# A four-layer decoder trunk: the opening runs on columns 0 to 511 alone, and the last norm has two sum banks

## The chip, the cores and the metric

The kernel runs on all 8 cores of one Trainium2 chip. Each core has TensorE (PE), VectorE (DVE), ScalarE (ACT), GpSimd (POOL) and SyncE (SP), and 16 DMA engines that serve the queues of SyncE (hardware_dynamic, q1) and of GpSimd (software_dynamic, q0). The metric is the device time of one execution on the slowest core, in microseconds. The cores don't talk to each other.

## The reference

Four layers of a hybrid decoder run over one prompt of 2048 tokens per core and 16 sample tokens per core (128 samples over 8 cores); D_MODEL is 1024, the branch width 512. Per layer:

```python
mod = jax.nn.silu(c) @ w_ada + b_ada
shift, scale, gate = jnp.split(mod[:, None, :], 3, axis=-1)
h = _rmsnorm(x, norm_g) * (1 + scale) + shift
p = h @ w_in                     # a_b a_c a_h a_g  b_u b_v b_g  c_x c_g  m_a m_b m_c
y_a = a_b * conv_out * silu(a_g)                 # width-3 conv of a_c * a_h
y_b = spatial_gate(gelu(b_u), layernorm(gelu(b_v))) * silu(b_g)
y_c = pooled(c_x) @ pool_w ... * silu(c_g)       # trailing means of 2, 4, 8, 16 tokens
merged = sum over a, b, c of sigmoid(m) * (y @ w_branch)
x = x + gate * (merged @ w_out)
```

At the end `y = _rmsnorm(x, final_g)`. The outputs are y of prompt and samples and the new states of each layer.

## The kernel before, in words

Activations lie transposed: features on the 128 partitions, in KC = 8 chunks (kc), tokens along the columns. xT holds x in f32, hT holds h in bf16. The prompt is worked in two halves (h = 0, 1) of 1024 columns; half 0 has two tiles of 512 columns (ti = 0, 1), half 1 three tiles (384, 384, 272 with the samples). A layer and a half make a unit: V projection, branch A, branch C, branch B, merge, output projection.

Weights lie in HBM as tiles of 128 x 4096 f32. GpSimd's queue loads them with a cast to bf16 into four slots, in the order in which `Plan` first uses them (L1476); a tile waits until the last reader of its slot's old tile is done. Every engine's program is written out by hand in one order, and `Plan` counts each kind of event, so that a wait is for a semaphore to reach a number. Two rings of PSUM banks matter here: `bank` (seven, bk0 to bk6) for the projections and `side` (one) for sums of squares and modulation products.

The opening (unit 0, half 0) differs from the other units. SyncE loads x of columns 0 to 511 (x_in0, 2 MB), cols, and x of columns 512 to 1023 in two pieces (L1499 to L1503). GpSimd asks for the first four tiles (two of w_ada with the scale part, CX, and one of w_ada) once x_in0 is there. ScalarE squares the chunks (L837), TensorE sums them over partitions with a matrix of ones (L591), ScalarE makes the factor by Ln and Exp (L854, L856), VectorE multiplies (L1165, "xh"), both make hT without the shift (L862, L1170). TensorE runs 16 warming matmuls (L608), then CX of both tiles, ada(0,0), and the CG gates (L573) with ada(0,1) between; the shift's part of the gates comes later through `bc` (L628). VectorE pools CX (L1142, L1150) and copies the gates to rawg (L1178); ScalarE applies SiLU to them (L885). Then hT with the shift, and V (L656) with the pooled products (L598), GELU of V on ScalarE (L906).

The end (last unit) runs `LAST_ORDER`, 32 output groups (t, j) over four column tiles of 384, 272, 256 and 128 columns (L809). VectorE adds each group to x (L1450), ScalarE squares it (L1005), TensorE sums it three groups later (L798) in the one `side` bank, `factor(t)` is Ln and Exp (L987, L989). The final product is made by ScalarE (times the gain, L997) and GpSimd (times the factor, L1491) for tiles 0, 1 and half of 2, by VectorE in one step for the rest (L1457). SyncE stores y (L1543) and at last the samples (ys, L1545).

Of the kernel before, what the change touches and what calls it, by code (L numbers as in the profile page):

```python
# [14 lines left out]
D = 1024  # L15
# [44 lines left out]
WARM = 16  # L60
# [15 lines left out]
def ada_places(l, h, nl):  # L76

    if l == 0 and h == 0:
        at = {"A": (0, 4), "M2": (0, 5), "M6": (1, 0), "M10": (1, 1)}
# [29 lines left out]
def on_gpsimd(t, kc):  # L109

    return t < 2 or (t == 2 and kc >= KC // 2)
# [7 lines left out]
class Plan:  # L119
# [4 lines left out]
    def __init__(self, nl):  # L124
        self.nl = nl
        self.total = {}
        self.at = {}
        self.taken = {ring: [] for ring in RINGS}
        self.place = {}
        self.freed = {}  # L130
        self.fill = {}
        self.fill_end = []
        self.steps()
# [31 lines left out]
    def steps(self):  # L165
        self.mark("scb")
        for ti in range(2):
            self.squares(0, 0, ti, range(KC))
            for kc in range(KC):
                if kc == 0:  # L170
                    self.take("side", "p_ms", (0, 0, ti), ("ln_first", ti))
                self.mark("p_sq", 0, 0, ti, kc)
            self.marks(("ln_first", "rstd_first"), ti)
        self.ada(0, 2)
        self.ada(0, 3)
        for ti in range(2):
            for kc in range(KC):
                self.mark("xh", ti, kc)
                self.mark("hp_dve" if kc < H_DVE else "hp_act", ti, kc)
        for g in range(4):  # L180
            self.pooled(0, 0, g)
        self.ada(0, 0)
        f = self.use("m", 0, 0, T_CG)
        for ti in range(2):
            for g in range(4):
                if ti and g == 2:
                    self.group("p_bc", (), ("bc",), (f,), ring="side")
                    self.mark("bc")
                k = (0, 0, g, ti)
                self.group("p_cg", k, ("cg_raw",) + k, (f,))  # L190
                self.mark("cg_raw", *k)
            if ti == 0:
                self.ada(0, 1)
        for ti in range(2):
            for g in range(4):
                self.mark("c_si", 0, 0, g, ti)
# [16 lines left out]
    def sum_of(self, l, h, ti, kcs, ring):  # L213
        for kc in kcs:
            if kc == 0:
                self.take(ring, "p_ms", (l, h, ti), ("ms", l, h, ti))
            self.mark("p_sq", l, h, ti, kc)

# [20 lines left out]
    def unit(self, l, h):  # L239
# [121 lines left out]
        if (l, h) != (self.nl - 1, 1):  # L361
# [6 lines left out]
            return  # L368
        for i, (t, j) in enumerate(LAST_ORDER):
            f = use("m", l, h, T_WO + j // 4)  # L370
            group("p_last", (t, j), ("x_last", t, j), (f,))
# [7 lines left out]
        for t in range(len(LAST_TILES)):  # L379
            for kc in range(KC):  # L380
                if on_gpsimd(t, kc):
                    mark("xg", t, kc)
                mark("fg" if on_gpsimd(t, kc) else "fy", 1, t, kc)

    def last_sum(self, t, j):
        if j == 0:
            self.take("side", "p_ms_last", (t,), ("ln_last", t))
        self.mark("p_sq_last", t, j)
# [4 lines left out]
class Prog:  # L393
# [99 lines left out]
    def alloc(self):  # L493
# [6 lines left out]
        for name in ("cols_in", "ident_in", "mask_in", "pw_in", "cc_in", "st_in", "x_in0", "x_in1", "x_in2", "x_in3", "x_in4", "x_in5", "ones_set", "c_tanh",  # L500
# [39 lines left out]
        self.cxf = [self.over("cxf%d" % i, [128, 16 + HALF], F32, "yA", 4 * (16 + HALF) * i) for i in range(2)]  # L540
# [20 lines left out]
    def pe(self, e):  # L561
# [40 lines left out]
        mean_square(0, 0, 1, range(KC), "side")  # L602
        e.wait_ge(*at("scb"))
        ada(0, 2)
        ada(0, 3)
        warm = self.rings["bank"][RINGS["bank"] - 1]
        for _ in range(WARM):
            e.matmul(warm[:, :].rearrange("p (a b) -> p a b", a=4), self.ones[:, :], self.ones[:, :].unsqueeze(1).broadcast_to([128, 4, 128]), start=True, stop=True)  # L608
        for g in range(4):
            w = slot("m", 0, 0, T_CX)  # L610
            e.wait_ge(*landed("m", 0, 0, T_CX))
            for ti, (c0, n, n_p) in enumerate(TILES[0]):
                if g == 0:
                    e.wait_ge(*at("hp_dve", ti, H_DVE - 1))
                    e.wait_ge(*at("hp_act", ti, KC - 1))
                bk = bank("p_cx", 0, 0, g, ti)
                project(bk[:, 0:n], lambda kc: w[:, (kc * 4 + g) * 128:(kc * 4 + g + 1) * 128], c0, n).then_inc(S["p_cx"], 1)
        ada(0, 0)
        w = slot("m", 0, 0, T_CG)
        e.wait_ge(*landed("m", 0, 0, T_CG))  # L620
        for ti, (c0, n, n_p) in enumerate(TILES[0]):
            for g in range(4):
                if ti and g == 2:
                    bk = bank("p_bc", ring="side")
                    e.wait_ge(*at("hf_dve", 0, 0))
                    for c in range(4):
                        for kc in range(KC):
                            ins = e.matmul(bk[:, c:c + 1], w[:, (c * 8 + kc) * 128:(c * 8 + kc + 1) * 128], self.shb[:, kc:kc + 1], start=kc == 0, stop=kc == KC - 1)  # L628
                    ins.then_inc(S["p_bc"], 1)
                bk = bank("p_cg", 0, 0, g, ti)  # L630
                project(bk[:, 0:n], lambda kc: w[:, (g * 8 + kc) * 128:(g * 8 + kc + 1) * 128], c0, n).then_inc(S["p_cg"], 1)
            if ti == 0:
                ada(0, 1)

        for l in range(nl):
            for h in range(2):
# [7 lines left out]
                for blk, rows, c0 in blocks_of(h):  # L644
# [46 lines left out]
                if (l, h) == (0, 1):  # L691
                    w = slot("m", l, h, T_CX)
# [101 lines left out]
        def last_sum(t, j):  # L794
            n = LAST_TILES[t][1]
            bk = bank("p_ms_last", t, ring="side") if j == 0 else got("side", "p_ms_last", t)
# [21 lines left out]
    def act(self, e):  # L818
# [9 lines left out]
        def square(l, h, ti, kc, ring="sq", kind="sq"):  # L828
            c0, n, n_p = TILES[h][ti]
            q = tile(ring, kind, l, h, ti, kc)  # L830
            if l:
                e.wait_ge(*at("xw", l - 1, h, kc, ti))
            elif (h, ti) == (0, 1):
                e.wait_ge(S["x_in1" if kc < 4 else "x_in5"], 16)
# [15 lines left out]
        for ti, (c0, n, n_p) in enumerate(TILES[0]):  # L850
# [7 lines left out]
        e.wait_ge(S["d_mod"], 1)  # L858
        for ti, (c0, n, n_p) in enumerate(TILES[0]):
            for kc in range(H_DVE, KC):  # L860
# [3 lines left out]
        for g in range(4):  # L864
            if g >= 2:
                e.wait_ge(*at("cxo", 0, 0, g - 2))
            for ti, (c0, n, n_p) in enumerate(TILES[0]):
                k = (0, 0, g, ti)
                e.wait_ge(*at("p_cx", *k))
                e.activation(out=self.cxf[g % 2][:, 16 + c0:16 + c0 + n], in_=got("bank", "p_cx", *k)[:, 0:n], func=AF.Copy).then_inc(S["cx"], 1)  # L870
        e.preload_act_table_set("silu_and_others")
# [791 lines left out]
```

## Time and profile before

| what | us |
|---|---|
| median of 3 runs | 2690.79 |
| lowest, highest | 2369.9, 2774.74 |
| profiled execution | 2369.88 |
| its span, slowest core (core 5) | 2367.9 |
| spans of the 8 cores | 2361.9 to 2367.9 |
| busy: TensorE | 2322.1 (98%) |
| busy: VectorE, ScalarE, GpSimd | 1624.6, 857.5, 117.9 |

Times in the trace are from the first instruction of a core. A timeline row is start, length, engine, line, operation, out<-in, shapes and count; in brackets the engine's idle time before it and what ended that. In the two ends of the span TensorE is not full: the first of 40 slices of the page has it at half, the last at seven tenths.

### The profile page before, as it was taken

The numbers are of one execution on the slowest core, as the hardware profiler recorded it, in microseconds if no ns is written. First come the engines' busy times: TensorE is split into PE (matmuls) and PEld (weight loads), VectorE is DVE, ScalarE is ACT, GpSimd is POOL, SyncE is SP. The second block draws the span as 40 slices with busy tenths as digits, with TensorE's granted clock in tenths as the row PEclk, the third lists the DMA queues.
The fourth block names the chain that finished last, engine by engine and source line by source line (L and its number), as shares of the span: only waits on it lengthen the run. The fifth ranks groups of instructions, "written<-read, shape, count | busy, mean of one in ns | idle before, by whom it ended". The sixth has DMA issues, their size and how long they took to land.

```text
span 2367.9 us, 44174 instructions; the slowest of 8 cores (2361.9 to 2367.9 us)
## 1 busy us (share of the span) xinstructions
PE 2322.1 (98%) x14324; PEld 1298.4 (55%) x14324; DVE 1624.6 (69%) x3296; ACT 857.5 (36%) x1606; POOL 117.9 (5%) x213
## 2 busy tenths in 40 slices
PE   5999999999999999999999999999999999999997
PEld 2444446666544445666654444566664444466665
DVE  4776676866767667776676667776676766768775
ACT  3433233433334323343233333343333433334334
POOL 0000000000000000000000000000000000000002
PEclk9999999999999999999999999999999999999999
DMA  9864555655455355564444546465453443545443
GB/s 182 149 148 84 99 111 97 98 92 90 90 90 90 72 94 96 84 111 89 83 79 88 91 74 121 71 91 99 90 90 72 73 73 71 106 77 74 79 94 115
DMA packets 54718, 223.50 MB, mean 94 GB/s; under 512 B 15008, under 2 KB 23072, under 8 KB 30944
## 3 DMA queue, kind: packets, MB, share of 16 engines
q0 software_dynamic: 27216, 194.52, 47.7%
q1 hardware_dynamic: 27280, 26.15, 3.8%
q8 instruction: 122, 2.00, 0.3%
q14 instruction: 100, 0.82, 0.1%
HBM read 405.14 MB, written 12.00 MB: 176 GB/s over the span
## 4 chain that ended last, share of the span: by engine, by line
PE 93%; DVE 3%; DMA 2%; issue 1%; ACT 1%; DVEq 0%; SPq 0%; ACTq 0%; POOLq 0%
PE bk L573 63%; PE bk L764 14%; PE bk L782 8%; PE bk L656 5%; DMA sb_xT<-xp 1%; PE bk L809 1%; PE side L582 1%; PE bk L598 1%; PE bk L727 1%; DMA sb_slot<-wa 0%; DVE sb_tmp L1142 0%; DVE sb_pm L1150 0%; DVE sb_xT L1165 0%; DVE sb_tmp L1043 0%; DVE sb_tmp L1372 0%
## 5 line engine op out<-in xcount | busy, mean ns | idle before, releaser
L573 PE MATMUL bk<-sb_hT,sb_slot 128*128 128x512 bf16 (+2 forms) x8960 | 1658.3, 338 | 2.7 <-DVE sb_tmp L1265 0.7
L573 PEld LDWEIGHTS bk<-sb_hT,sb_slot 128*128 128x128 bf16 x8960 | 872.5, 98 | 688.8 <-issue 8.5
L976 ACT ACTIVATE sb_tmp<-bk 128x512 f32<-128x512 f32 (+2 forms) x480 | 247.2, 515 | 696.0 <-PE bk L573 632.0
L1372 DVE SCALAR_TENSOR_TENSOR sb_tmp<-sb_tmp,bk 128x512 f32<-128x512 f32 (+2 forms) x480 | 277.6, 583 | 299.8 <-PE bk L764 259.7
L782 PE MATMUL bk<-sb_mg,sb_slot 128*128 128x512 bf16 (+2 forms) x1088 | 196.3, 343 | 0.0
L1476 POOL DMA_DIRECT2D sb_slot<-wm x160 | 85.3, 533 | 1928.2 <-PE bk L573 1430.2
L782 PEld LDWEIGHTS bk<-sb_mg,sb_slot 128*128 128x128 bf16 x1088 | 106.5, 98 | 88.7
L929 ACT ACTIVATE sb_tmp<-sb_zbuf,sb_colsT 128x512 f32<-128x512 f32 (+2 forms) x80 | 58.2, 728 | 234.0 <-DVE sb_zbuf L1256 234.0
L764 PE MATMUL bk<-sb_yC,sb_slot 128*128 128x384 bf16 (+2 forms) x640 | 137.8, 338 | 0.0
L764 PE MATMUL bk<-sb_yB,sb_slot 128*128 128x384 bf16 (+2 forms) x640 | 137.8, 338 | 0.0
L764 PE MATMUL bk<-sb_yA,sb_slot 128*128 128x384 bf16 (+2 forms) x640 | 137.8, 338 | 0.0
L842 ACT ACTIVATE sb_hT<-sb_tmp,sb_modT 128x384 bf16<-128x384 f32 (+2 forms) x144 | 87.3, 626 | 116.8 <-DVE sb_tmp L1076 116.8
L656 PE MATMUL bk<-sb_slot,sb_hT 128*128 128x512 bf16 (+1 forms) x544 | 120.2, 379 | 0.0
L1379 DVE TENSOR_TENSOR sb_mg<-sb_tmp,sb_tmp 128x512 bf16<-128x512 f32 (+2 forms) x160 | 94.3, 589 | 29.4 <-DVE sb_tmp L1372 29.4
L1379 DVE TENSOR_TENSOR sb_tmp<-sb_tmp,sb_tmp 128x512 f32<-128x512 f32 (+2 forms) x160 | 94.2, 589 | 17.4 <-DVE sb_tmp L1372 0.9
L1423 DVE SCALAR_TENSOR_TENSOR sb_xT<-bk,sb_modT,sb_xT 128x512 f32<-128x512 f32 (+2 forms) x136 | 88.8, 655 | 22.6 <-PE bk L782 21.9
L1260 DVE SCALAR_TENSOR_TENSOR sb_tmp<-sb_zbuf,sb_colsT,sb_tmp 128x512 f32<-128x512 f32 (+2 forms) x80 | 51.5, 644 | 61.6 <-ACT sb_tmp L929 61.4
L764 PEld LDWEIGHTS bk<-sb_yB,sb_slot 128*128 128x128 bf16 x640 | 62.6, 98 | 49.1
L764 PEld LDWEIGHTS bk<-sb_yC,sb_slot 128*128 128x128 bf16 x640 | 62.6, 98 | 49.1
L764 PEld LDWEIGHTS bk<-sb_yA,sb_slot 128*128 128x128 bf16 x640 | 62.6, 98 | 49.1
L656 PEld LDWEIGHTS bk<-sb_slot,sb_hT 128*128 128x128 bf16 (+1 forms) x544 | 52.6, 97 | 64.6 <-issue 2.1
L1076 DVE SCALAR_TENSOR_TENSOR sb_tmp<-sb_xT,sb_gsP,sb_rstd 128x384 f32<-128x384 f32 (+2 forms) x144 | 87.3, 625 | 0.0
(158 smaller groups left out, 1755.8 us busy)
## 6 DMA issues: line engine op xcount, KB each, us to landing
sb_slot<-wm POOLq DMA_DIRECT2D x160, 1024.0 KB, 9.0
sb_slot<-wa POOLq DMA_DIRECT2D x24, 1024.0 KB, 8.6
yp<-sb_xT SPq DMA_DIRECT2D x4, 1024.0 KB, 10.0
sb_xT<-xp SPq DMA_DIRECT2D x3, 1024.0 KB, 28.2
sb_xT<-xp SPq DMA_DIRECT2D x2, 1536.0 KB, 22.8
sb_xT<-xp SPq DMA_DIRECT2D x1, 2048.0 KB, 11.4
sb_lnv<-lnv SPq DMA_DIRECT2D x8, 256.0 KB, 10.1
yp<-sb_xT SPq DMA_DIRECT2D x4, 512.0 KB, 3.0
```

The lines of the kernel that those rows point to most:

```text
L573: ins = e.matmul(bk, weights(kc), self.hT[:, kc, c0:c0 + wd], start=kc == 0, stop=kc == KC - 1)
L656: ins = e.matmul(bk[0:rows, :], self.hT[:, kc, c0:c0 + rows], w[:, kc * 512:(kc + 1) * 512], start=kc == 0, stop=kc == KC - 1)
L764: ins = e.matmul(bk[:, 0:n], block(base + 8 + k4), self.yb[br][:, k4, c0:c0 + n], start=k4 == 0, stop=k4 == 3)
L782: ins = e.matmul(bk[:, 0:n], w[:, b * 128:(b + 1) * 128], self.mg[:, kc, c0:c0 + n], start=kc == 0, stop=kc == KC - 1)
L842: e.activation(out=self.hT[:, kc, c0:c0 + n_p], in_=got("tmp", "hx", l, h, ti, kc)[:, 0:n_p], func=AF.Identity, bias=self.modT[:, l % 2, k ...
L929: e.activation(out=acc[:, 0:n_p], in_=self.zbuf[m % 2][:, 2 + c0:2 + c0 + n_p], func=AF.Identity, bias=cb, scale=w2).then_inc(S["a_cv"], 1)
L976: e.activation(out=gt[:, 0:n], in_=got("bank", "p_gt", *k)[:, 0:n], func=AF.Tanh, scale=0.5).then_inc(S["gt"], 1)
L1076: e.scalar_tensor_tensor(out=t[:, 0:n_p], in0=self.xT[:, kc, x0:x0 + n_p], scalar=self.gsP[:, kc:kc + 1], in1=self.rstd[:, c0:c0 + n_p], o ...
L1372: e.scalar_tensor_tensor(out=gt[:, 0:n], in0=gt[:, 0:n], scalar=1.0, in1=got("bank", "p_br", *k)[:, 0:n], op0=ALU.add, op1=ALU.mult).then_ ...
L1379: e.tensor_tensor(out=o, in0=acc[:, 0:n], in1=gt[:, 0:n], op=ALU.add).then_inc(S["mg"], 1)
L1423: e.scalar_tensor_tensor(out=self.xT[:, j, x0:x0 + n_p], in0=bk[:, 0:n_p], scalar=self.modT[:, l % 2, 16 + j, 0:1], in1=self.xT[:, j, x0:x ...
L1476: e.dma_start(out=self.slots[f % NSLOT][:, :], in_=src).then_inc(self.w_in[f % NSLOT], 16)
```

## The change

Opening: x of columns 0 to 511 comes as six chunks (x_lo) and two (x_hi), and GpSimd asks for weights behind x_lo. x of columns 512 to 1023 is issued last, in four pieces (x_q0 to x_q3), behind SyncE's wait for the CX tile. CG is now the fourth tile. All engines first do columns 0 to 511; the later ones follow. CX of the later columns runs with kc outermost over four banks; all of their unshifted hT is made by ScalarE, and their gates go from the bank through SiLU without a copy. The pooling buffers are four instead of two. Warming matmuls are 12 instead of 16, behind the first hT piece. poolw is loaded in a first quarter and a rest.

End: the sums of tiles 1 and 3 use a bank of the ring of seven, those of 0 and 2 the side bank; the output groups use the other six. GpSimd makes 16 final products (tile 0, half of 1, half of 2) instead of 20; VectorE makes finals of tile 1 between the adds of tile 2, and half of tile 3 in one instruction. ys is stored behind tile 1.

```diff
-WARM = 16
+WARM = 12
+X_LO = 6
+FIRST_GATES = ((1, 0), (1, 1), (0, 0), (0, 1), (0, 2), (0, 3), (1, 2), (1, 3))
...
 def on_gpsimd(t, kc):
 
-    return t < 2 or (t == 2 and kc >= KC // 2)
+    return t == 0 or (t < 3 and kc < KC // 2)
+
+
+def finals_behind(t, j):
+
+    if t == 2 and j >= KC // 2:
+        return [(1, j)]
+    if (t, j) == (3, KC - 1):
+        return [(2, kc) for kc in range(KC // 2, KC)]
+    return []
...
+        e.wait_ge(*landed("m", 0, 0, T_CX))
+        e.wait_ge(*at("hp_dve", 0, H_DVE - 1))
+        e.wait_ge(*at("hp_act", 0, KC - 1))
         for g in range(4):
...
+            bk = bank("p_cx", 0, 0, g, 0)
+            project(bk[:, :], lambda kc: wx[:, (kc * 4 + g) * 128:(kc * 4 + g + 1) * 128], 0, 512).then_inc(S["p_cx"], 1)
+        mean_square(0, 0, 1, range(4), "side")
+        e.wait_ge(*landed("m", 0, 0, T_CG))
+        first_gate(0, 0)
+        first_gate(0, 1)
+        first_gate(0, 2)
+        mean_square(0, 0, 1, range(4, KC), "side")
+        first_gate(0, 3)
+        bks = [bank("p_cx", 0, 0, g, 1) for g in range(4)]
+        for kc in range(KC):
+            e.wait_ge(*at("hp_act", 1, kc))
+            for g in range(4):
+                ins = e.matmul(bks[g][:, :], wx[:, (kc * 4 + g) * 128:(kc * 4 + g + 1) * 128], self.hT[:, kc, 512:1024], start=kc == 0, stop=kc == KC - 1)
...
+        first_gate(1, 0)
         ada(0, 0)
...
+        ada(0, 1)
+        first_gate(1, 1)
...
+            ring = "bank" if t % 2 else "side"
+            bk = bank("p_ms_last", t, ring=ring) if j == 0 else got(ring, "p_ms_last", t)
...
             if k == ("a", 0, 2):
-                e.wait_ge(S["x_in0"], 16)
+                e.wait_ge(S["x_lo"], 16)
...
-        e.dma_start(out=self.xT[:, :, 0:512], in_=xp[:, :, 0:512]).then_inc(S["x_in0"], 16)
-        e.dma_start(out=self.colsT[:, :], in_=d["cols"][:, :]).then_inc(S["cols_in"], 16)
-        e.dma_start(out=self.xT[:, 0:4, 512:1024], in_=xp[:, 0:4, 512:1024]).then_inc(S["x_in1"], 16)
-        e.dma_start(out=self.xT[:, 4:8, 512:1024], in_=xp[:, 4:8, 512:1024]).then_inc(S["x_in5"], 16)
+        for name, q in (("x_lo", range(X_LO)), ("x_hi", range(X_LO, KC))):
+            e.dma_start(out=self.xT[:, q.start:q.stop, 0:512], in_=xp[:, q.start:q.stop, 0:512]).then_inc(S[name], 16)
+            if q.start:
+                e.dma_start(out=self.colsT[:, :], in_=d["cols"][:, :]).then_inc(S["cols_in"], 16)
+        e.wait_ge(*self.landed("m", 0, 0, T_CX))
+        for q in range(4):
+            e.dma_start(out=self.xT[:, 2 * q:2 * q + 2, 512:1024], in_=xp[:, 2 * q:2 * q + 2, 512:1024]).then_inc(S["x_q%d" % q], 16)
```

The first place is TensorE's order in the opening, from the warming matmuls on. Before (slots 87, 88 and 85 hold CX, ada(0,0) and CG; `side` rows are sums or modulation products):

```order
L608 MATMUL bk<-sb_ones 128x512 x16
L573 MATMUL bk<-sb_hT,sb_slot_87 128x512 [waits w_in2,hp_dve,hp_act]
L573 MATMUL bk<-sb_hT,sb_slot_87 128x512 x7
L573 MATMUL bk<-sb_hT,sb_slot_87 128x512 [waits hp_dve,hp_act]
L573 MATMUL bk<-sb_hT,sb_slot_87 128x512 x7
L573 MATMUL bk<-sb_hT,sb_slot_87 128x512 [waits w_in2]
L573 MATMUL bk<-sb_hT,sb_slot_87 128x512 x15
```

And now (slot 89 holds CX, slot 90 CG):

```order
L662 MATMUL bk<-sb_ones 128x512 [waits hp_dve]
L662 MATMUL bk<-sb_ones 128x512 x11
L619 MATMUL bk<-sb_hT,sb_slot_89 128x512 [waits w_in2,hp_dve,hp_act]
L619 MATMUL bk<-sb_hT,sb_slot_89 128x512 x31
L637 MATMUL side<-sb_sq_117,sb_ones 128x512 [waits mod,sq]
L637 MATMUL side<-sb_sq_118,sb_ones 128x512 [waits sq]
L637 MATMUL side<-sb_sq_119,sb_ones 128x512 [waits sq]
L637 MATMUL side<-sb_sq_120,sb_ones 128x512 [waits sq]
L619 MATMUL bk<-sb_hT,sb_slot_90 128x512 [waits w_in3]
L619 MATMUL bk<-sb_hT,sb_slot_90 128x512 x23
L637 MATMUL side<-sb_sq_117,sb_ones 128x512 [waits sq]
```

Before, the sums of columns 512 to 1023 stood ahead of everything shown; now the first four of them stand between CX and the gates of columns 0 to 511, and four more behind 24 gate matmuls.

The second place is the end of VectorE's program, from the last adds on. Before (L1450 adds, L1457 finals):

```order
L1450 SCALAR_TENSOR_TENSOR sb_xT<-bk,sb_modT,sb_xT 128x256 [waits p_last] x8
L1450 SCALAR_TENSOR_TENSOR sb_xT<-bk,sb_modT,sb_xT 128x128 [waits p_last] x8
L1457 SCALAR_TENSOR_TENSOR sb_xT<-sb_xT,sb_colsT,sb_rstd 128x256 [waits rstd_last,sq_last] x4
L1457 SCALAR_TENSOR_TENSOR sb_xT<-sb_xT,sb_colsT,sb_rstd 128x128 [waits rstd_last,sq_last] x8
L467 UNCONDITIONAL_BRANCH
```

And now (L1537 adds, L1544 finals):

```order
L1537 SCALAR_TENSOR_TENSOR sb_xT<-bk,sb_modT,sb_xT 128x256 [waits p_last] x5
L1544 SCALAR_TENSOR_TENSOR sb_xT<-sb_xT,sb_colsT,sb_rstd 128x272 [waits rstd_last,sq_last]
L1537 SCALAR_TENSOR_TENSOR sb_xT<-bk,sb_modT,sb_xT 128x256 [waits p_last]
L1544 SCALAR_TENSOR_TENSOR sb_xT<-sb_xT,sb_colsT,sb_rstd 128x272 [waits rstd_last,sq_last]
L1537 SCALAR_TENSOR_TENSOR sb_xT<-bk,sb_modT,sb_xT 128x128 [waits p_last] x8
L1544 SCALAR_TENSOR_TENSOR sb_xT<-sb_xT,sb_colsT,sb_rstd 128x256 [waits rstd_last,sq_last] x4
L1554 TENSOR_TENSOR sb_xT<-sb_xT,sb_rstd 128x4x128 [waits rstd_last,xg]
L1544 SCALAR_TENSOR_TENSOR sb_xT<-sb_xT,sb_colsT,sb_rstd 128x128 [waits rstd_last,sq_last] x4
```

Four finals of tile 1 have moved between the last adds of tile 2 (two of the four pairs are shown), and behind the last add nine instructions are left instead of twelve.

## Rows read from the trace of the kernel before

**Rows 1.** The page's chain that ended last, shares by engine.
```profile
PE 93%; DVE 3%; DMA 2%; issue 1%; ACT 1%; DVEq 0%; SPq 0%; ACTq 0%; POOLq 0%
```

**Rows 2.** Timeline of the opening, 0 to 100 us, slowest core.
```profile
13.53 1.24 POOL L1476 DMA_DIRECT2D sb_slot<-wa  x2 [12.83 <-DMA sb_xT<-xp]
...
31.36 2.19 ACT L837 ACTIVATE sb_sq<-sb_xT 128x512 bf16<-128x512 f32 x4 [9.47 <-DMA sb_xT<-xp]
...
36.91 1.01 PE L582 MATMUL side<-sb_scb,sb_slot 128*128 128x17 bf16 x32 [0.59 <-DVE sb_modT L1096]
...
37.77 6.25 PE L608 MATMUL bk<-sb_ones 128*128 128x512 bf16 x16
...
44.58 14.23 PE L573 MATMUL bk<-sb_hT,sb_slot 128*128 128x512 bf16 x64 [0.56 <-DVE sb_hT L1170]
...
54.44 1.28 DVE L1142 TENSOR_TENSOR_SCAN sb_tmp<-sb_cxf,sb_tmp 128x512 f32<-128x512 f32 x1
...
59.35 0.53 POOL L1476 DMA_DIRECT2D sb_slot<-wm  x1 [20.36 <-PE bk L573]
...
59.52 1.28 ACT L871 ACT_TABLE_LOAD   x1
...
73.59 3.78 ACT L885 ACTIVATE sb_rawg<-sb_rawg,sb_bc 128x512 f32<-128x512 f32 x6 [1.86 <-DVE sb_bc L1197]
...
75.60 1.89 PE L656 MATMUL bk<-sb_slot,sb_hT 128*128 128x512 bf16 x8
...
82.03 0.60 ACT L906 ACTIVATE sb_tmp<-bk 128x512 f32<-128x512 f32 x1
```

**Rows 3.** DMA issues at 1.51, 13.53, 14.2, 14.76, 15.28, 59.35, 69.79: us to landing.
```profile
sb_xT<-xp SPq DMA_DIRECT2D x1, 2048.0 KB, 11.4
...
sb_slot<-wa POOLq DMA_DIRECT2D x1, 1024.0 KB, 12.4
...
sb_slot<-wa POOLq DMA_DIRECT2D x1, 1024.0 KB, 18.1
...
sb_slot<-wm POOLq DMA_DIRECT2D x1, 1024.0 KB, 23.9
...
sb_slot<-wa POOLq DMA_DIRECT2D x1, 1024.0 KB, 29.9
...
sb_slot<-wm POOLq DMA_DIRECT2D x1, 1024.0 KB, 10.4
...
sb_mask<-mask SPq DMA_DIRECT2D x1, 64.0 KB, 11.4
```

**Rows 4.** DMA queues (packets, MB, share) in 128:138; then 118:124, x alone.
```profile
q0 software_dynamic: 213, 1.61, 89.1%
q1 hardware_dynamic: 213, 0.25, 13.5%
...
DMA packets 1075, 1.63 MB, mean 271 GB/s; under 512 B 16, under 2 KB 1075, under 8 KB 1075
```

**Rows 5.** TensorE's matmuls in 37.7:43.2; core 0, columns stretch, length, busy, PEclk, DMA.
```profile
L608 PE MATMUL bk<-sb_ones 128*128 128x512 bf16 x13 | 5.6, 622 | 0.0
...
19.50:30.00 10.50, 2.81 (x6) 0.58 (x6) 3.50 (x6) 2.86 (x6) 0.00 (x0) 0.50 1.02 175
...
42.00:50.00 8.00, 7.91 (x38) 3.42 (x36) 6.44 (x14) 3.07 (x6) 0.00 (x0) 1.00 1.02 170
```

**Rows 6.** The end: waits of TensorE, groups of VectorE, and timelines.
```profile
PE side L798 <- ACT sb_nwb L987: 2.8, 3, 1.2
...
L1457 DVE SCALAR_TENSOR_TENSOR sb_xT<-sb_xT,sb_colsT,sb_rstd 128x256 f32<-128x256 f32 x4 | 3.6, 964 | 0.0
...
L1457 DVE SCALAR_TENSOR_TENSOR sb_xT<-sb_xT,sb_colsT,sb_rstd 128x128 f32<-128x128 f32 x8 | 2.2, 342 | 0.0
...
2349.71 0.48 DVE L1450 SCALAR_TENSOR_TENSOR sb_xT<-bk,sb_modT,sb_xT 128x256 f32<-128x256 f32 x1 [0.50 <-PE bk L809]
...
2356.51 3.32 POOL L1491 TENSOR_TENSOR sb_xT<-sb_xT,sb_rstd 128x256 f32<-128x256 f32 x4 [2.79 <-ACT sb_xT L997]
...
2363.73 0.88 SPq L1545 DMA_DIRECT2D ys<-sb_xT  x1
```

More of the change, by code:

```diff
@@ L166, in steps @@
         self.mark("scb")
[L167 to L173, printed above, removed]
+        self.first_norm(0)
         self.ada(0, 2)
         self.ada(0, 3)
-        for ti in range(2):
[L177 to L196, printed above, removed]
+        self.first_hat(0)
+        for g in range(4):
+            self.first_cx(0, g)
+        self.first_norm(1)
+        f = self.use("m", 0, 0, T_CG)
+        for g in range(4):
+            self.group("p_cg", (0, 0, g, 0), ("cg_raw", g), (f,))
+            self.mark("cg_raw", g)
+        self.first_hat(1)
+        for g in range(4):
+            self.first_cx(1, g)
+            self.mark("cxo", 0, 0, g)
+        self.ada(0, 0)
+        self.ada(0, 1)
+        self.group("p_bc", (), ("bc",), (f,), ring="side")
+        self.mark("bc")
+        for g in range(4):
+            self.group("p_cg", (0, 0, g, 1), ("c_si", 0, 0, g, 1), (f,))
+        for ti, g in FIRST_GATES:
+            self.mark("c_si", 0, 0, g, ti)
+        for ti in range(2):
             for kc in range(KC):
@@ L217, in sum_of, with first_norm, first_hat, first_cx @@
             self.mark("p_sq", l, h, ti, kc)
+    def first_norm(self, ti):
+        self.squares(0, 0, ti, range(KC))
+        self.take("side", "p_ms", (0, 0, ti), ("ln_first", ti))
+        for kc in range(KC):
+            self.mark("p_sq", 0, 0, ti, kc)
+        self.marks(("ln_first", "rstd_first"), ti)
+    def first_hat(self, ti):
+        for kc in range(KC):
+            self.mark("xh", ti, kc)
+            self.mark("hp_dve" if ti == 0 and kc < H_DVE else "hp_act", ti, kc)
+    def first_cx(self, ti, g):
+        k = (0, 0, g, ti)
+        self.group("p_cx", k, ("cx",) + k, (self.use("m", 0, 0, T_CX),))
+        self.mark("cx", *k)
+        self.tmp("sc", k, ("cxo", 0, 0, g))
+        self.take("pm", "pm", k, ("p_yc",) + k)
+        self.marks(("sc", "pm"), *k)
     def pooled(self, l, h, g):
@@ L618, in pe @@
-        ada(0, 0)
[L619 to L633, printed above, removed]
+            bk = bank("p_cx", 0, 0, g, 0)
@@ L635, in pe @@
+        first_gate(1, 0)
+        ada(0, 0)
+        ada(0, 1)
+        first_gate(1, 1)
+        bk = bank("p_bc", ring="side")
+        e.wait_ge(*at("hf_dve", 0, 0))
+        for c in range(4):
+            for kc in range(KC):
+                ins = e.matmul(bk[:, c:c + 1], wg[:, (c * 8 + kc) * 128:(c * 8 + kc + 1) * 128], self.shb[:, kc:kc + 1], start=kc == 0, stop=kc == KC - 1)
+        ins.then_inc(S["p_bc"], 1)
+        first_gate(1, 2)
+        first_gate(1, 3)
         for l in range(nl):
@@ L1151, in pooled @@
                                        op0=ALU.mult, op1=ALU.subtract).then_inc(S["pm"], 1)
+            if last not in parts:
+                return
             if h == 0:
@@ L1318, in dve @@
                     if g < 4:
-                        pooled(l, h, g)
+                        pooled(l, h, g, range(len(tiles)))
                     if g:
```

210 lines of the change are left out of this document (129 added, 81 removed).

## The prediction

> **What bounds the kernel now.** I read the chain of waits first: 93% of it is TensorE [rows 1]. The trunk is one run of matmuls that the diff leaves alone, so only its two ends can move. The profiled execution took 2369.88 us, its slowest core 2367.9; the other 1.98 us are constant. Of the three runs shown the lowest is 2369.9 and the median 2690.79. Nothing in the profile accounts for those 320.9 us more, so my sum is made against 2369.88 and holds for an execution like it. About 2% (47 us) is what a measurement of this kernel can tell from no change.
>
> **The opening before.** The timeline shows x of columns 512 to 1023 as what ends last: the squares wait for it until 31.36. Then come the modulation products, 16 warming matmuls, the first projection at 44.58, V at 75.60, and the first GELU on ScalarE at 82.03 [rows 2]. From there to 109 it is a chain of ScalarE and VectorE work that the diff doesn't touch; so I carry the opening's price as the shift of that GELU.
>
> **The weights come earlier.** The 2 MB of x landed 11.4 us after 1.51, at 12.9, and GpSimd asked at 13.53. The four tiles landed 12.4, 18.1, 23.9 and 29.9 us after their issues, so at 25.9, 32.3, 38.7 and 45.2: 6.4 apart [rows 2, 3]. A quarter of 2.1 MB less at 271 GB/s [rows 4] is 1.9 us. On a quiet queue a tile took 10.4 us rather than 12.4 [rows 3]. I take 3 us of this (between 1.9 and 3.9): scale tiles at 23 and 29.3, CX at 35.7, and now CG as the fourth at 42.1. ada(0,0) and ada(0,1) are asked for once the first two tiles are used, at 24 and 30.5. They stand behind CG at 48.5 and 54.9, and the first quarter of poolw (0.8) at 55.7. The second scale product ends at 30.3, the hT pieces run from 31.0 to 33. Twelve warming matmuls at 0.43 (13 of them took 5.6 [rows 5]) start behind the first piece and end at 36.6, and CX for columns 0 to 511, 32 matmuls at 0.22 (64 took 14.23 [rows 2]), runs to 43.7. Its start comes 8 us before 44.58.
>
> **x comes much later.** SyncE now waits for CX before it issues x of columns 512 to 1023, behind which mask, ident, biasP and the states stand too. In that time queue q0 is never empty (CG, two tiles, poolw). The mask had 128 packets and landed after 11.4 us [rows 3]; at 21.3 packets per us these take 6.0, so the first moved 5.4 us after its issue. x starts at 41.1. Until q0 runs dry (56.5 with 4 to 5% lost to x) it moves 328 packets. The other 696 are 1.43 MB at 271 GB/s [rows 4], 5.3 us. The second quarter-transfer is there at 58.2, the last at 62.0, where x was complete at 31.3 before [rows 2].
>
> The Trainium skill ("DMA: Bandwidth & Descriptors", Queues, rings and completion order) says that an engine takes turns between queue rows by packet. The trace agrees with the turns, 213 to 213. The same section lets a packet hold 9 to 17 descriptors; by that x would get about as many bytes as the weights, which is rival B.
>
> **What waits for it on TensorE.** The order of instructions puts four sums of squares of the late columns ahead of the CG gates; in order, the engine stands at them from 43.7 to 58.9 while CG has been there since 42.1. Nothing covers these 15 us. Two sums at 54 are too little to keep the clock: on core 0 the granted clock was 0.50 in a stretch with 2.81 us of matmuls in 10.50, and 1.00 under dense work [rows 5]. So the three gates (24 matmuls) run half at 0.43 and end at 67.9, and the four last sums at 68.8. Then:
> - ln, exp, first product, first scaled piece: four 512-column steps of 0.6 to 0.7 with gaps, 72.0.
> - 32 matmuls of late CX: 78.9. V's tile is asked for then and lands 10.4 later, 89.3 [rows 3].
> - gate(1,0) 1.7, ada(0,0) 1.0: 81.6.
> - ada(0,1) waits for modulation(0,0), which on VectorE stands behind one pooled half. That needs its copy (after a 1.28 table load), a 1.28 scan and a product [rows 2]: 82.2, and the product ends at 83.2.
> - gate 1.7, bc 1.0, two gates 3.4: V starts at 89.3, against 75.60.
> - ScalarE: eight SiLUs of 0.65 from 86.6, three scaled pieces, table load: first GELU at 95.3, against 82.03 [rows 2]. VectorE's three pooled halves and its pieces end at 96.3, together with it.
>
> The opening costs **+13.3** (9 to 16: the clock 1.5 either way, the start of x 2). Edits that cost nothing: fewer warming matmuls and the removed copies of late gates lie inside waits; the four cxf tiles remove waits for cxo that are not late; the poolw split only shortens q0 by 2.4 us. Uncovered they would be under 2 together. Moving CX's kc loop outside adds no instruction.
>
> **The end.** TensorE waited three times, 2.8 us in all, for the one sum bank [rows 6]. The second bank removes these; then the x_last adds and squares set the pace. VectorE ends now with four finals of 256 columns at 0.96 and eight of 128 at 0.34 [rows 6], from 2356.5 to 2362.2. The 0.96 falls wholly under GpSimd's four products (2356.51, 3.32 long); a 256-column add, whose one input is a sum bank, took 0.48 [rows 6], and I take this for a final without GpSimd. In the new order the finals of tile 1 go between adds, where two or three still meet GpSimd: VectorE falls 1.5 behind and catches up in tile 3. The factor of tile 2 comes at 2353.0, the last at 2356.4. The finals of tile 2 still run against GpSimd (3.5), then come one 4x128 product 0.6 and four finals 1.1: the last at 2358.5 instead of 2362.2. ys, whose issue was last at 2363.73, goes ahead and gives 0.7 more. **-4.4** (-2.0, if only part of the 2.8 comes through, to -6.0, without collisions).
>
> The Trainium skill ("SBUF — State Buffer", SBUF: two separate sides) says that VectorE with two SBUF inputs and GpSimd shut each other out of one port pair, a whole instruction at a time. The trace agrees, 0.96 against 0.48.
>
> **Sum:** 2369.88 + 13.3 - 4.4 = **2378.8** (A, own range 2374 to 2384).
>
> **Rivals.**
> - *B, x is not starved.* x gets its share by bytes: at half of 271 GB/s, 2.1 MB take 15.5 us, the second quarter is there at 49 and the last at 56.6. CG, slowed by it, lands at 49 to 50; the gates end at 56, the sums at 57 rather than 68.8. Opening +1.6; with full priority 0.5. With the tail: 2367.1, down to 2364 with the full -6.0. This is the one that ends below before. For it: nothing that the trace shows for 2 KB packets beside weights. Against it: 213 to 213. It decides once x gets over 2 packets per packet of weights. Chance 0.20.
> - *C, a tile of branch A late.* T_A 0 is asked for at 89.4 and lands at 99.8; TensorE wants it at 104.8. If its landing takes over 15 us (state packets and the poolw rest), one tile pitch of 6.4 is added: 2385.2. Chance 0.05.
> - *D, the end gains nothing.* The eight finals moved between adds all run at 0.96 and hold back x_last, the squares and the last factor by as much as the bank gives: 2383.2. The point is 0.5 us of VectorE time over TensorE's pace per group; four groups have it, half of what is needed. Chance 0.08.
>
> **Numbers.** A 0.67. The range reaches from B's far end to just past C: 2364 to 2386, leaving out under 2 in 10 with the bounds of A. All cases lie within 47 us of before: faster by over 2% 0.01, within 0.97, slower 0.02.
>
> **What would show it.** Right: x lands between 57 and 64; one wait of TensorE of about 15 us at the sums of squares, with a granted clock of half after it; q0 and q1 equal in packets from 41 to 56; V near 89; at the end no wait for the sum bank and the last final near 3.7 us sooner relative to the last projection. Wrong: x complete by 50, or CG landing at 49; or a last final that keeps its distance. What would upset the total: a first x packet much before 41, or GpSimd's products lasting into the last finals.

## The result

The changed kernel takes 2380.34 us (median of 5 runs, 2379.12 to 2382.6). Its ratio to the kernel before is 1.0046, with a 95% interval of 1.0034 to 1.0058: slower by 8 to 14 us, a small loss that is clear of its own interval. Ratios leave out executions in which the cores of one die ran at a lower clock; that is why the 2690.79 of the kernel before plays no part in them. The predicted 2378.8 lies 1.5 below the median. The profiled execution took 2382.6.

| us | before | changed |
|---|---|---|
| slowest core, profiled | 2367.9 (core 5) | 2381.1 (core 1) |
| mean of the eight cores, profiled | 2364.4 | 2375.7 |
| first CX product starts, mean of cores | 41.75 | 36.13 |
| first V product starts: mean, slowest core | 72.7, 75.6 | 89.3, 94.1 |
| first GELU: mean, slowest core | 79.15, 82.03 | 95.15, 99.92 |
| first GELU to the end of the span, mean | 2285.2 | 2280.6 |

The last two lines split the whole change: +16.0 in the opening, -4.6 at the end, +11.4 together. The trunk between them hardly moved: from the first to the last GELU of V a core takes 1992.3 us before and 1992.5 changed, means of the eight cores.

### The profile page after: what moved, and what is told of

It reads as the page before. It is cut to its first block, busy times and chain, and to the rows that moved or that the text cites. A ratio compares the mean times of both kernels' runs of the same rounds, so it can differ in the third digit from the quotient of the medians.

```text
span 2381.1 us, 44157 instructions; the slowest of 8 cores (2371.5 to 2381.1 us)
## 1 busy us (share of the span) xinstructions
PE 2321.7 (98%) x14320; PEld 1298.8 (55%) x14320; DVE 1620.1 (68%) x3288; ACT 859.2 (36%) x1611; POOL 115.6 (5%) x210
## 4 chain that ended last, share of the span: by engine, by line
PE 94%; DMA 3%; DVE 1%; issue 1%; ACT 0%; DVEq 0%; POOL 0%; SPq 0%; ACTq 0%; POOLq 0%
PE bk L619 64%; PE bk L826 14%; PE bk L844 8%; PE bk L717 5%; DMA sb_xT<-xp 2%; PE bk L872 1%; DMA sb_slot<-wm 1%; PE side L628 1%; PE bk L644 1%; PE bk L789 0%; DMA sb_slot<-wa 0%; PE bk L680 0%; DVE sb_tmp L1123 0%; DVE sb_tmp L1459 0%; ACT sb_tmp L1039 0%
## 5 line engine op out<-in xcount | busy, mean ns | idle before, releaser
L1005 ACT ACTIVATE sb_tmp<-sb_zbuf,sb_colsT 128x512 f32<-128x512 f32 (+2 forms) x80 | 58.2, 728 | 235.8 <-DVE sb_zbuf L1343 235.8
L907 ACT ACTIVATE sb_hT<-sb_tmp,sb_modT 128x384 bf16<-128x384 f32 (+2 forms) x144 | 87.2, 626 | 117.2 <-DVE sb_tmp L1156 117.2
## 6 DMA issues: line engine op xcount, KB each, us to landing
sb_xT<-xp SPq DMA_DIRECT2D x3, 1536.0 KB, 27.9
```

The lines of the kernel that those rows point to most:

```text
L907: e.activation(out=self.hT[:, kc, c0:c0 + n_p], in_=got("tmp", "hx", l, h, ti, kc)[:, 0:n_p], func=AF.Identity, bias=self.modT[:, l % 2, k ...
L1005: e.activation(out=acc[:, 0:n_p], in_=self.zbuf[m % 2][:, 2 + c0:2 + c0 + n_p], func=AF.Identity, bias=cb, scale=w2).then_inc(S["a_cv"], 1)
```

## The profile after

The timeline of the opening on core 1, the slowest. Columns: start, busy time, engine, line, operation, output from input, count, and in brackets the idle time ahead of it and what ended it.

```profile
12.82 1.24 POOL L1570 DMA_DIRECT2D sb_slot<-wa  x2 [12.13 <-DMA sb_xT<-xp]
...
37.03 2.21 SPq L1600 DMA_DIRECT2D sb_xT<-xp  x4
37.98 7.44 PE L619 MATMUL bk<-sb_hT,sb_slot 128*128 128x512 bf16 x32
...
57.02 1.15 ACT L902 ACTIVATE sb_sq<-sb_xT 128x512 bf16<-128x512 f32 x2 [10.90 <-DMA sb_xT<-xp]
57.79 1.11 PE L637 MATMUL side<-sb_sq,sb_ones 128*128 128x512 bf16 x2 [12.37 <-ACT sb_sq L902]
64.23 1.15 ACT L902 ACTIVATE sb_sq<-sb_xT 128x512 bf16<-128x512 f32 x2 [6.06 <-DMA sb_xT<-xp]
65.00 1.10 PE L637 MATMUL side<-sb_sq,sb_ones 128*128 128x512 bf16 x2 [6.11 <-ACT sb_sq L902]
...
65.90 7.10 PE L619 MATMUL bk<-sb_hT,sb_slot 128*128 128x512 bf16 x24
...
72.84 1.03 PE L637 MATMUL side<-sb_sq,sb_ones 128*128 128x512 bf16 x4
...
77.12 7.07 PE L680 MATMUL bk<-sb_hT,sb_slot 128*128 128x512 bf16 x32 [1.53 <-ACT sb_hT L930]
...
94.10 1.89 PE L717 MATMUL bk<-sb_slot,sb_hT 128*128 128x512 bf16 x8
...
99.92 0.60 ACT L982 ACTIVATE sb_tmp<-bk 128x512 f32<-128x512 f32 x1
```

CX starts at 37.98 where it had started at 44.58 [rows 2]. Then TensorE stands twice at the sums of squares (L637), 12.37 and 6.11 us, both times because ScalarE's squares (L902) stood at the landing of x. The three gates run behind that wait: 24 matmuls in 7.1 us, 0.30 each, where 32 behind them take 7.07, 0.22 each. The granted clock of the same core, by stretches (columns: stretch, length, busy time and count of TensorE, its weight loads, VectorE, ScalarE and GpSimd, the clock, the DMA share, GB/s):

```profile
36.00:66.00 30.00, 11.53 (x43) 4.31 (x41) 8.72 (x19) 5.12 (x9) 0.00 (x0) 0.72 0.97 178
66.00:100.00 34.00, 31.88 (x225) 15.26 (x224) 20.44 (x41) 22.09 (x35) 3.17 (x6) 0.95 0.28 51
```

Its two levels are 1.2 and 2.4 GHz; the mean was 0.72 of the higher while TensorE mostly waited, 0.95 after it, so the first gates ran at the lower. And the DMA engines had no spare time then (0.97). What they did is in the queues of that core between 44 and 54 (packets, MB, share of the engines):

```profile
q0 software_dynamic: 180, 1.34, 81.3%
q1 hardware_dynamic: 182, 0.37, 17.4%
```

182 packets of x for 180 of weights: turn for turn, as in [rows 4], and at a fifth of the bytes.

At the end the 2.8 us of waits for the sum bank [rows 6] are gone. First the waits of TensorE on core 1 (line, releaser, total, times, longest); then VectorE's finals of tile 2 in 2371.8 to 2374.1 (count, shortest, median and longest in ns), and GpSimd's products:

```profile
PE bk L861 <- ACT sb_sq L1080: 0.9, 3, 0.4
...
L1544 DVE SCALAR_TENSOR_TENSOR sb_xT<-sb_xT,sb_colsT,sb_rstd x4: 472/590/943, 2371.9 to 2373.7; 128x256 f32<-128x256 f32 x4
...
2370.19 2.96 POOL L1585 TENSOR_TENSOR sb_xT<-sb_xT,sb_rstd 128x256 f32<-128x256 f32 x4 [2.71 <-ACT sb_rstd L1065]
```

Of these four finals of 256 columns the first two, under GpSimd's products, take 707 and 943 ns, and the last two, once these are over (2373.15), 474 and 472. Before, all four stood beside the products and took 940 to 1028.

## The experiments

Times with a ratio are against the kernel before, run on the same chip. "Mean of cores" is the average of all spans of the runs compared; it shifts less by chance than the slowest core of each run, which is what the time counts. For before it was 2364.5.

| kernel | ratio and interval | mean of cores against before | first GELU, mean and slowest |
|---|---|---|---|
| before | 1 | 0 | 79.2, 82.0 |
| changed | 1.0046 (1.0034 to 1.0058) | +11.4 | 95.2, 99.9 |
| end alone | 0.9972 (0.9962 to 0.9983) | -5.4 | 80.3, 83.0 |
| opening alone | 1.0074 (1.006 to 1.0088) | +18.0 | 95.3, 98.8 |
| x at once | 1.0002 (0.9993 to 1.0011) | +0.9 | 85.8, 86.9 |
| gates ahead | 1.0025 (1.0015 to 1.0035) | +6.9 | 91.1, 93.0 |
| half weights | 1.0042 (1.0028 to 1.0057) | +9.1 | 93.2, 96.7 |
| x alone | 1.0031 (1.0018 to 1.0043) | +5.6 | 90.2, 93.4 |
| end, one bank | 0.9993 (0.9983 to 1.0004) | -2.8 | 79.9, 89.5 |
| third order | 0.9971 (0.9959 to 0.9983) | -5.6 | 78.2, 80.1 |
| third order, sums aside | 0.9948 (0.9934 to 0.9962) | -8.8 | 75.8, 77.4 |

### Each half alone

The first kernel is that of before with the diff's edits to the last half group (`finals_behind`, `take_last`, `last_sum`, `scaled_by_gain`, the request of ys); the second has all the others.

> The kernel before with the new end alone: second sum bank, finals split by halves of the tiles, x*gain with the squares, ys asked for early; the opening is that of before. Theory (the end gives 4.7 us, as the traces put it from the first GELU to the last landing; the rest is the opening's loss): 4.5 to 4.9 us below before, ratio 0.998, sum-bank waits of TensorE gone. Rival 1 (the end gains only in the profiled execution, or only behind a late opening): within 1 us of before. Rival 2 (more than 4.7, and the opening lost correspondingly more): 6 us or more below.

> The kernel before with the new opening alone (x in two pieces, weights behind three quarters, x of columns 512 to 1023 behind the CX tile, the new order of the first products); the end is that of before. Theory (the two parts add, and the opening loses what the comparison of the whole leaves, 11 + 4.7): 15 to 17 us above before, the first GELU on the slowest core near 99. Rival (each profile's slowest core exaggerates it; the opening loses the 13.3 that was forecast): 12.5 to 14 us above.

The end gives 6.6 us by the ratio and 5.4 by the mean; the opening costs 17.5 and 18.0. Their sum is 10.9 and 12.6, against 10.9 and 11.4 of the whole: they add, within about 1 us. The opening came out 0.5 to 1.0 us above what I expected of this run (15 to 17), the end above its 4.9 by 1.7 by the ratio and 0.5 by the mean. By the time that is what rival 2 of the end foretold, more than 6 us and an opening that loses correspondingly more; by the mean it lies between. Not all of the 18.0 lies ahead of the GELU: that moved by 16.1, and behind it this kernel took 2286.3 where before took 2285.2. What makes this last 1.1 us is not shown. The opening's 13.3 of the prediction is outside the interval of this run (14.2 to 20.9); the end's 4.4 is inside its own (4.0 to 9.0).

### The wait of SyncE taken out

```diff
-        e.wait_ge(*self.landed("m", 0, 0, T_CX))
         for q in range(4):
             e.dma_start(out=self.xT[:, 2 * q:2 * q + 2, 512:1024], ...
```

> The changed kernel with one wait of the SyncE queue taken out: x of columns 512 to 1023 is asked for right behind x of columns 0 to 511 and the columns, as in the kernel before, instead of when the CX tile has landed. Everything else of the new opening and end stays. Theory (the opening's whole loss is TensorE's wait for these pieces): the last of the pieces lands before 30 us; TensorE goes on with sums and gates right behind the first CX product at 45; ScalarE's squares end near 51, the second CX product starts at 55 to 56, first V product near 73, first GELU near 79 (before 82 on its slowest core), so 1 to 4 us less than the old opening, and with the end 5 to 9 us below before, 16 to 20 below the changed kernel. Rival (the new order of the products itself costs: more half-clock stretches, four sums late): the opening stays 5 us or more above the old one, total at or above before.

Measured 1.0002: 10 us below the changed kernel, not 16 to 20, and no gain on before, as the rival had it. The expectation failed in two places. First, it kept the weights' landings of the changed kernel. TensorE on core 5 (the idle time in brackets ends with the landing of each scale tile):

```profile
27.07 1.00 PE L628 MATMUL side<-sb_scb,sb_slot 128*128 128x17 bf16 x32 [9.27 <-DMA sb_slot<-wa]
34.82 1.01 PE L628 MATMUL side<-sb_scb,sb_slot 128*128 128x17 bf16 x32 [6.75 <-DMA sb_slot<-wa]
...
42.52 7.34 PE L619 MATMUL bk<-sb_hT,sb_slot 128*128 128x512 bf16 x32
51.22 1.93 PE L637 MATMUL side<-sb_sq,sb_ones 128*128 128x512 bf16 x4 [1.36 <-ACT sb_sq L902]
52.99 7.03 PE L619 MATMUL bk<-sb_hT,sb_slot 128*128 128x512 bf16 x24
59.85 1.03 PE L637 MATMUL side<-sb_sq,sb_ones 128*128 128x512 bf16 x4
60.72 1.89 PE L619 MATMUL bk<-sb_hT,sb_slot 128*128 128x512 bf16 x8
64.14 7.07 PE L680 MATMUL bk<-sb_hT,sb_slot 128*128 128x512 bf16 x32 [1.54 <-ACT sb_hT L930]
```

With the 2 MB of x ahead of and beside them the two tiles come at 27.1 and 34.8, and CX starts at 42.5, on average at 42.1 where the changed kernel has 36.1. What x's late request had bought was those 6 us; what it cost was 14.9 us between CX and V (53.2 in the changed kernel, 38.3 here, means of the cores).

Second, the rows show what the rival said: even with x there, CX to V takes 38.3 us against 31.0 before. Two groups of sums (2.9) stand on TensorE's path, two waits (1.4 and 1.5) for ScalarE's squares and pieces, and the three gates take 7.0 where 24 dense matmuls take 5.3. So of the 16.0 us of the opening, 9.4 are x (95.2 to 85.8), 6.6 the rest of the new opening (85.8 to 79.2), in the main the order of the products. That is good to about 1 us: in three profiles of the old opening (before, end alone, end with one bank) the mean GELU lay at 79.2, 80.3 and 79.9.

### Gates ahead of the sums

```diff
-        mean_square(0, 0, 1, range(4), "side")
         e.wait_ge(*landed("m", 0, 0, T_CG))
         first_gate(0, 0)
         first_gate(0, 1)
         first_gate(0, 2)
+        mean_square(0, 0, 1, range(4), "side")
```

> The changed kernel with three gate products moved ahead of the first four sums of columns 512 to 1023 on TensorE, so that they run in the wait for x instead of behind it. Theory (behind the wait TensorE's 7.1 us of gates stand between x's last squares, at 68 on core 1, and the sums 4 to 7, at 72.8): the sums end near 69, everything behind them 4.7 to 5 us earlier, total 4 to 5 us below the changed kernel. Rival (something else than TensorE's order is late behind the wait, as VectorE's pieces or the weights for V): less than 1 us.

1.0025 against 1.0046, 5.0 us, and 4.5 by the mean: as expected. CG had been there since 42.2 on average (44.6 on core 1); the order on TensorE made three gates wait for x that do not need it.

### Who gets the DMA engines

In the first kernel the weights' packets are made half as large, in the second x has the engines to itself.

```diff
+            if f in (3, 4, 5):
+                for c in (0, 2048):
+                    e.dma_start(out=self.slots[f % NSLOT][:, c:c + 2048], in_=src[:, c:c + 2048]).then_inc(...)
```

> The changed kernel with the three weight tiles behind CX (CG and two of the modulation) each asked for in two halves of their columns, so that GpSimd's queue moves 256 packets of 4 KB a tile instead of 128 of 8 KB. Same bytes, same order, same waits for x. A packet of 8 KB and one of x take about 0.82 + 0.14 us of a DMA engine, one of 4 KB and one of x about 0.41 + 0.14: x's first quarter lands near 50 instead of 57, its second near 58 instead of 62 to 64, the last near 64 to 67 as before, since the bytes in front of it are the same. Sums 0 to 3 and the three gates then start 5 us earlier, sums 4 to 7 wait for the last quarter: 3 to 5 us below the changed kernel. Rival (the queues share bytes or time, not packets): the pieces land where they did, and the time is that of the changed kernel within 1 us.

```diff
+            if k == ("m", 0, 0, T_CG):
+                e.wait_ge(S["x_q3"], 16)
```

> The changed kernel with one wait added: GpSimd asks for the CG tile (and all behind it) only when the last quarter of x of columns 512 to 1023 has landed. Theory (the pieces are slow only because of the other queue): alone they take 6 to 8 us plus 2 to land, so x is whole at 46 to 48 instead of 65 to 68. CG's tile is then asked for at 47 and lands at 57 to 58 instead of 43; the gates start there instead of at 66, and what is behind them comes 7 to 9 us earlier: 6 to 9 us below the changed kernel, still above the kernel before. Rival (asking late for the weights costs as much as it gives, the bytes being the same): within 2 us of the changed kernel or above.

The queues on core 1, with half packets in 44 to 54, then with x alone in 40 to 46:

```profile
q0 software_dynamic: 370, 1.32, 80.9%
q1 hardware_dynamic: 365, 0.70, 23.5%
```

```profile
q1 hardware_dynamic: 965, 1.85, 88.6%
```

Twice as many packets of weights carry the same 1.32 MB, and x moves with them: 365 packets and 0.70 MB instead of 182 and 0.37. By bytes or by time x's part would have stayed. On core 1 its first quarter landed at 48.6 instead of 57.0 and the second at 56.3 instead of 64.2, but there x was asked for 2.8 us earlier too (34.2 and 37.0). Over the eight cores the requests lie alike (35.4 and 35.5), and the first quarter landed 13.9 us behind them instead of 19.3. This settles the mechanism of the stall: one packet for one packet, whatever their size.

Both forecasts of the time were too good. Half packets gave 0.9 us by the ratio (2.3 by the mean), not 3 to 5; by the time alone the rival (within 1 us) can't be told from this, only the packets refute it. For the gates the second quarter counts, and on average it came at 57.4 instead of 59.7: I had forecast 58, but counted from 62 to 64. The time gives less than the mean, as on the slowest core, 6, the second quarter landed at 60.2 and the last sums came at 69.6, against 72.8 on the slowest core of the changed kernel, but its way from the GELU to the end was 2284.0 and not the usual 2280 to 2281. The timeline of TensorE has most of that in one place outside both ends, a modulation tile of the trunk that landed late on this core:

```profile
250.58 0.96 PE L628 MATMUL side<-sb_scb,sb_slot 128*128 128x17 bf16 x32 [2.40 <-DMA sb_slot<-wa]
```

In before the same product waited 1.06 on core 5, in the changed kernel 1.13 on core 1 and 2.45 on core 2; on half of the cores of each it did not wait. It shows with both openings, not always on the same cores, and falls into every comparison of the slowest ones. x alone gave 3.6 us (5.8 by the mean), not 6 to 9: x was through before 46 but for three packets, GpSimd asked for CG at 47.24, and TensorE then waited 10.35 us for it, until 57.9 on core 1. The forecast's steps came out within 2 us on that core (V at 87.2 against 94.1), but I had taken core 1, the worst of one profile, for all.

### The two parts of the end

The new end with all four sums in the one bank (`p_ms_last` always in the "side" ring).

> The kernel before with the new end, but all four sums of squares in the one bank, as before: the new split of the finals, x*gain beside the squares and the early request of ys stay. It tells the two halves of the end's 6.6 us apart. Theory (as forecast: the waits for the bank, 2.8 us in three pieces, are about half the gain): 2.5 to 3.5 us more than the new end, so 3 to 4 us below before. Rival (the bank waits were covered by slack behind them, and the split of the finals is all the gain): within 1 us of the new end alone.

By the time the second bank is worth 5.0 us (0.9993 against 0.9972), by the mean of cores 2.6, and by the stretch from the first GELU to the end 2.2 (2281.9 against 2279.7, with 2285.2 before). The last is free of the opening: about 3.3 us come from the split of the finals and ys, about 2.2 from the bank. Kernels with the same end differ in this stretch by up to 1.1 (2279.7 to 2280.7 with the new end, 2285.2 and 2286.3 with the old), so the second figure is no surer than that; it lies a little below the 2.5 to 3.5 expected. Against before the kernel gained 1.7 us by the ratio, inside its interval, and 2.8 by the mean, where 3 to 4 was expected. In this kernel TensorE again waits 2.8 us for the bank. I trust the stretch over the ratio, for the profiled run shows a core whose opening, the same as before, came 10 us late:

```profile
39.59 2.14 PE L618 MATMUL side<-sb_sq,sb_ones 128*128 128x512 bf16 x4 [17.52 <-ACT sb_sq L865]
...
52.25 14.01 PE L600 MATMUL bk<-sb_hT,sb_slot 128*128 128x512 bf16 x62 [1.65 <-ACT sb_hT L890]
```

ScalarE's squares there stood until 38.81 for x of columns 512 to 1023, which in before came between 25.2 and 31.4 on the eight cores. The queues of that core in 20 to 30:

```profile
q0 software_dynamic: 205, 1.55, 94.0%
q1 hardware_dynamic: 153, 0.28, 8.9%
```

What was left of x when the weights began to flow (at about 17) crept on beside them, with 153 packets to 205. Why it was so much on this core is not shown. The old opening has the fault of the new one in small: a tail of x beside weights, and behind it, in order on TensorE, the modulation products that do not need it.

### A third order of the opening

x and weights are asked for at the moments of before, with CG as the fourth tile; both modulations go ahead of everything of columns 512 to 1023. Twelve warming matmuls, the late CX by kc over four banks and the late gates without a copy stay as in the changed kernel. For TensorE, against before (VectorE's `modulation(0, 3)` goes ahead of its x*rstd likewise; the other four sums follow behind the first group of CX):

```diff
         mean_square(0, 0, 0, range(KC), "side")
-        mean_square(0, 0, 1, range(KC), "side")
         ada(0, 2)
         ada(0, 3)
+        mean_square(0, 0, 1, range(4), "side")
```

> A third order of the opening, with the new end. x and the weights are asked for as in the kernel before (x whole ahead of the weights); TensorE does both modulation products (0,2) and (0,3) ahead of the sums of columns 512 to 1023, VectorE both modulations ahead of x*rstd of columns 512 to 1023, which in the kernel before stood between them; the first CX product goes by column halves. In the profile before, the first CX product started at 41.7 on average and 44.6 on the slowest core, and the first V product 31.0 later. Theory (it waited for the tail of x and for 4.9 us of VectorE between the two modulations): CX starts at 38 to 39, V 33 later (2 us of sums now lie between), first GELU near 77 on all cores, against 79.2 on average and 82.0 on the slowest, so 2 to 5 us from the opening and 6.6 from the end: 8 to 11 us below before. Rival (the CX tile itself or the second half's chain is late): opening as before or worse, total 4 to 7 us below before.

> The third order of the opening again (e8), with the sums of columns 512 to 1023 in a bank of the main ring, so that four of them run behind the first eight and the other four behind modulation (0,3), none between the CX products; ScalarE does all eight squares before its first pieces of hT, and VectorE x*rstd of columns 512 to 1023 ahead of the first pooled window. In e8 the first V product came 32.9 us behind the start of CX, with 1.0 of sums and a wait of 1.1 for hT between the CX products. Theory (these two are all that lies on TensorE's path there): 30.8 us from CX to V, first GELU at 76 on average (e8: 78.2, before: 79.2), mean span of the cores 2 us below e8, 7.5 below before; the slowest core 8 to 10 us below before. Rival (the squares on ScalarE ahead of hT make the CX product wait for the tail of x on some cores): the mean falls, but one core per execution stays 3 us or more above, total as e8.

The third order gave 6.9 us where I expected 8 to 11: the rival's figure, no more than the end gives alone. Its steps: CX at 39.45 on average (expected 38 to 39), V 32.9 later as expected, GELU at 78.2, only 1.0 before the old opening, which is no more than that one's own profiles differ by. Of the 2.3 us that CX came earlier, 1.9 were spent by V, with sums and a wait between the CX products. What it did change is the spread: the cores of a run lie 4.6 us apart instead of 6.5.

With the sums moved out of the way in e9, TensorE on core 4 shows the path nearly without a gap (0.64 us for VectorE, in the part left out):

```profile
26.23 1.00 PE L628 MATMUL side<-sb_scb,sb_slot 128*128 128x17 bf16 x32 [4.21 <-DMA sb_slot<-wa]
32.48 1.01 PE L628 MATMUL side<-sb_scb,sb_slot 128*128 128x17 bf16 x32 [5.25 <-DMA sb_slot<-wa]
33.34 1.87 PE L637 MATMUL bk<-sb_sq,sb_ones 128*128 128x512 bf16 x4
35.10 3.89 PE L664 MATMUL bk<-sb_ones 128*128 128x512 bf16 x12
39.03 7.07 PE L619 MATMUL bk<-sb_hT,sb_slot 128*128 128x512 bf16 x32
45.94 7.07 PE L675 MATMUL bk<-sb_hT,sb_slot 128*128 128x512 bf16 x32
52.85 8.80 PE L619 MATMUL bk<-sb_hT,sb_slot 128*128 128x512 bf16 x40
...
69.87 1.89 PE L715 MATMUL bk<-sb_slot,sb_hT 128*128 128x512 bf16 x8
```

CX to V is 30.8 us, as expected, and the mean of cores 8.8 below before (3.2 below e8, 2 expected). The time is 2359.16 us, ratio 0.9948 (0.9934 to 0.9962), 12.3 us below before, more than the 8 to 10 forecast, since the spread fell to 3.1 us, where before's was 7.4 in the same session. The rival, a core that waits for x's tail, did not show in these runs. This version beats both kernels, and the new end is part of it.

## Why the prediction was right or wrong

- **Turns at the DMA engines**: right. 182 packets to 180, and the half packets show that it is packets. That set B (x gets its bytes) aside.
- **CX at 36.6, x's second quarter at 58.2, last sums, late CX at 72.0, V at 89.3, GELU at 95.3**: right, for the average core. Measured means: 36.1, 59.7, the end of the last sums 69.1 (forecast 68.8), late CX 72.4, V 89.33, GELU 95.15. These steps were off by up to 1.5 us; that V and GELU agree within 0.2 is in part luck, as x was later and the gates were cheaper than forecast.
- **The step that failed is "V starts at 89.3, against 75.60", and with it "The opening costs +13.3"**, a term mis-sized by about 3 to 5 us: measured +16.0 between the means, +17.9 between the slowest cores, 17.5 and 18.0 with the opening alone. I worked out a typical new opening from round figures (6.4 apart, 328 packets) and subtracted from it the old opening of the slowest core, whose x had landed at 31.4 while the other seven had 25.2 to 29.7 (mean 27.9). That core's lateness, 2.9 us over the mean GELU, is a chance of that opening, and the new one doesn't inherit it: core 5 lost only 12.5 and was no longer the slowest. The new opening has its own late core, with x's second quarter at 64.2 and V at 94.1, 4.8 over the mean. The bounds 9 to 16 took in the clock and the start of x, not this.
- **The late core has no fixed number.** In the five runs of the changed kernel the longest span was on core 1 twice (2381.1, 2379.6), on core 7 twice (2378.1, 2378.7) and on core 4 once (2377.5), with a mean over all cores of 2375.9. So the longest span of a run is a typical core's plus 3 to 4 us for these two kernels, and both must be read with that term or both without it.
- **"4 to 5% lost to x"**: too small. Beside x the weights of core 1 flowed at 180 packets in 10 us; alone, 128 took 6.4. That is 10%. It is of the size of the 1.5 us by which the second quarter came later than forecast.
- **The clock**: right in kind, a little dear. On core 1 the granted clock was 0.50 in the wait and in the first gates. The 24 matmuls took 7.10 us where dense ones take 5.3: at 0.22 more for each slow one that is about a third of them, not half, and the sum had put them at 7.8.
- **The end, -4.4**: -4.6 in the profile, -5.4 to -6.6 alone. The bank's waits vanished as said, but give about 2.2 of their 2.8; the rest is finals and ys. The four finals of tile 2 were put at 3.5 us and took 2.4, as GpSimd's products had begun 1.7 us ahead of them. D is refuted: four finals, not the eight that it names, went between adds at 0.60 to 0.73, and TensorE waited 0.9 us for squares where it had waited 0.8 before.
- **C**: did not come. The tile of branch A was asked for at 94.8 on core 1, and between 90 and 140 TensorE waited for no DMA on any core.
- **Sum**: +13.3 should have been about +16, -4.4 about -5: +11, as measured. The opening was put too cheap and the end too small a gain, so the two misses cancelled in part; the time was inside the range because the range had 3 us to spare on that side. That is its width, not the sum.

What stays open: why x's tail is much longer on a core now and then, and why the modulation tile near 250 lands late on some cores.

## What to carry to other kernels

A transfer of small packets that is asked for while another queue is full took here as many turns as it had packets. Count packets, not bytes, and ask for it while the engines are free, or hold the other queue back; and put nothing in order behind it that doesn't need it.

When eight cores decide by the slowest, work out the change for the typical core on both sides. Subtracting the slowest core of one profile from a typical forecast is wrong by the spread.

Before work is made to start earlier, look at what it does until the point where the next stage starts: CX 5.6 us earlier was worth nothing while x and the sums, squares and pieces behind it stood on the same path. The version that won left the requests for x where they had been, took away what stood in front of CX without need, and kept the sums from between the CX products.

## What the runs showed of the hardware

- Two DMA queues with work share by packets: 182 to 180 with 2 KB against 8 KB, 365 to 370 against 4 KB. The Trainium skill ("DMA: Bandwidth & Descriptors", Queues, rings and completion order) has each engine drain one packet of a row before it goes to the next; the traces agree.
- x alone moved 965 packets, 1.85 MB, in 6 us, 308 GB/s; beside weights the same queue moved 0.37 MB in 10 us.
- VectorE's final of 256 columns: 707 and 943 ns while GpSimd works on SBUF, 474 and 472 as soon as it stops, within one group of four. The Trainium skill ("SBUF — State Buffer", SBUF: two separate sides) calls the shared port pair an exclusive lock. The trace agrees in so far as the final is slower beside the products; GpSimd's take 740 each, and no final shows a wait of just one of them.
- One core in a run can have its tail of x 8 to 13 us later than the others (38.8 against 25.7 to 30.5), with the same program and the same requests.
